# Every eighth weight load behind the first trunk as two transfers of 120 and 8 partitions

### Which function is being tuned?

```python
def _layer(x, conv_buf, mem_k, mem_v, p):
    mo, new_buf, vn = _mixer(_rmsnorm(x, p['g_mix']), conv_buf, p)
    x = x + mo
    x = x + _cross_attn(_rmsnorm(x, p['g_xattn']), mem_k, mem_v, p['w_xq'], p['w_xo'])
    x = x + _peer(_rmsnorm(x, p['g_ffn']), p['w_pq'], p['sub_keys'], p['peer_u'], p['peer_v'])
    return x, new_buf, vn

# in _peer, per row t with its 128 chosen experts ib and gates gb:
        ue = jnp.take(peer_u, ib, axis=0).astype(tb.dtype)
        a = jax.nn.gelu(jnp.einsum('td,ted->te', tb, ue))
        ve = jnp.take(peer_v, ib, axis=0).astype(tb.dtype)
        return jnp.einsum('te,ted->td', gb * a, ve)
```

### Which lines change?

Of the seated units of the second to fourth trunk, those whose seat is a multiple of 8 are loaded by two transfers one behind the other: partitions 0 to 119 and partitions 120 to 127. Both add 16 to the semaphore of the slot, and TensorE waits for the count that has all transfers of the slot so far in it.

```diff
+ROWS_FIRST, APART_EVERY = 120, 8
...
     SEAT = {u: i for i, u in enumerate(seated)}
+    in_two = {u for u in seated if u[0] and SEAT[u] % APART_EVERY == 0}
+    LANDED = {u: 16 * sum(1 + (v in in_two) for v in seated[SEAT[u] % SLOTS:SEAT[u] + 1:SLOTS]) for u in seated}
...
-                sp.dma_start(dst, src).then_inc(apart_in[n] if u in apart_units else unit_in[SEAT[u] % SLOTS], 16)
+                if u in in_two:
+                    sp.dma_start(dst[0:ROWS_FIRST], src[0:ROWS_FIRST]).then_inc(unit_in[SEAT[u] % SLOTS], 16)
+                    sp.dma_start(dst[ROWS_FIRST:P], src[ROWS_FIRST:P]).then_inc(unit_in[SEAT[u] % SLOTS], 16)
+                else:
+                    sp.dma_start(dst, src).then_inc(apart_in[n] if u in apart_units else unit_in[SEAT[u] % SLOTS], 16)
...
-                    pe.wait_ge(unit_in[SEAT[u] % SLOTS], 16 * (SEAT[u] // SLOTS + 1))
+                    pe.wait_ge(unit_in[SEAT[u] % SLOTS], LANDED[u])
```

### What does the profiler show before the change?

How to read it: one execution, slowest core, us unless ns; L and a number is a source line. 1 busy time by engine, 2 the same in 40 slices (tenths; PEclk the granted TensorE clock), 3 DMA queues, 4 the chain that set the end, 5 groups by cost and what they waited for, 6 DMA issues and landing times. The chain is left out here.

```text
span 4236.0 us, 37163 instructions
## 1 busy us (share of the span) xinstructions
PE 3293.2 (78%) x11224; PEld 1960.4 (46%) x11224; DVE 2920.8 (69%) x5930; ACT 1011.8 (24%) x2939; POOL 2567.3 (61%) x2318
## 2 busy tenths in 40 slices
PE   9999989898688688786677679887689657655556
PEld 7866636665455235574354337553445222222211
DVE  2110678986678777888786789987867666576643
ACT  1002321122323221122124420121323222222133
POOL 0000575685566676777676776776667766766665
PEclk9999999999899899887888879897889889888876
DMA  7786899999999999999999999999999999999998
GB/s 290 286 308 236 314 337 373 372 403 407 374 374 388 357 365 385 413 413 410 412 406 382 379 370 377 409 413 406 396 387 389 377 358 367 363 375 374 372 360 334
DMA packets 445838, 1568.51 MB, mean 370 GB/s; under 512 B 41572, under 2 KB 45956, under 8 KB 440008
## 3 DMA queue, kind: packets, MB, share of 16 engines
q0 software_dynamic: 331776, 1208.11, 73.6%
q1 hardware_dynamic: 113864, 358.04, 22.0%
HBM read 1558.76 MB, written 53.36 MB: 381 GB/s over the span
## 5 line engine op out<-in xcount | busy, mean ns | idle before, releaser
L1009 POOL DMA_INDIRECT urow<-in_peer_u_dram,idx x1152 | 1311.3, 1138 | 1116.4 <-DVE idx L1947 437.2
L1009 POOL DMA_INDIRECT vrow<-in_peer_v_dram,idx x1152 | 1253.8, 1088 | 537.3 <-issue 335.0
L1077 PE MATMUL ps<-vrow,diag 128*128 128x512 f32 (+1 forms) x2068 | 1006.2, 709 | 455.7 <-DMA vrow<-in_peer_v_dram,idx 213.2
L1104 PE MATMUL ps<-RH,W 128*128 128x256 f32 (+1 forms) x4544 | 1173.2, 419 | 98.6 <-issue 50.6
L1104 PEld LDWEIGHTS ps<-RH,W 128*128 128x128 f32 x4544 | 888.4, 197 | 389.4 <-issue 121.2
L1813 DVE CUSTOM_DVE_ANT_0 urow<-urow,T 128x1024 f32<-128x1024 f32 x712 | 869.7, 1225 | 196.0 <-DMA urow<-in_peer_u_dram,idx 106.1
L1077 PEld LDWEIGHTS ps<-vrow,diag 128*128 128x128 f32 (+1 forms) x2068 | 352.2, 203 | 1058.9 <-issue 910.9
L1829 DVE SCALAR_TENSOR_TENSOR X<-vrow,wts,X 128x1024 f32<-128x1024 f32 x590 | 760.2, 1288 | 109.7 <-issue 81.3
L1813 DVE CUSTOM_DVE_ANT_0 urow<-urow,ps 128x1024 f32<-128x1024 f32 x376 | 452.2, 1221 | 266.1 <-DMA urow<-in_peer_u_dram,idx 194.3
L1508 ACT ACTIVATE gel<-dots 128x4 f32<-128x4 f32 x288 | 58.9, 204 | 1659.7 <-DVE dots L1813 1198.5
L1526 ACT ACTIVATE diag<-ident,wts 128x128 f32<-128x128 f32 (+1 forms) x645 | 224.6, 372 | 342.6 <-PE ps L1077 161.4
(11 more groups left out here) (271 smaller groups left out, 2317.5 us busy)
## 6 DMA issues: line engine op xcount, KB each, us to landing
W<-pack SPq DMA_DIRECT2D x44, 2048.0 KB
W<-in_w_in_dram SPq DMA_DIRECT2D x32, 2048.0 KB
pack<-in_w_in_dram SPq DMA_DIRECT2D x12, 2048.0 KB, 12.6
urow<-in_peer_u_dram,idx POOLq DMA_INDIRECT x1152
vrow<-in_peer_v_dram,idx POOLq DMA_INDIRECT x1152
W<-in_w_mix_o_dram SPq DMA_DIRECT2D x8, 2048.0 KB
W<-in_w_pq_dram SPq DMA_DIRECT2D x8, 2048.0 KB
W<-in_cache_mem_k_dram SPq DMA_DIRECT2D x8, 2048.0 KB
```

Source lines behind the costliest of these rows:

```text
L1009: return pool.indirect_dma_start(ring[:, slot, :], None, table, bass.IndirectOffsetOnAxis(ap=idx[:, q % TSLOT, e:e + 1], axis=0))
L1077: o = pe.matmul(out, diag[:, pe_turn[m] % NDIAG, 0:rows], vrow[:, m % NV, b * 512:(b + 1) * 512], start=m in pe_first, stop=m in pe_last)
L1104: m = pe.matmul(pf(name), slot(u)[:, k, c % BLK * P:c % BLK * P + P], src[:, k, 0:ncols(name[0] % 2)], start=(k == 0), stop=(k == KC - 1))
```

### How long did it take before?

| | |
|---|---|
| time, median of 3 runs | 4232.15 us (4229.24 to 4232.65) |
| profiled execution, its own time | 4237.83 us |
| span of the profiled execution | 4236.0 us |
| busy: PE / PEld / DVE / ACT / POOL | 3293.2 / 1960.4 / 2920.8 / 1011.8 / 2567.3 us |
| gathers (queue q0, software): MB, share of 16 engines | 1208.11, 73.6% |
| other transfers (q1, hardware): MB, share of 16 engines | 358.04, 22.0% |
| HBM read and written over the span | 381 GB/s |

### Faster or slower?

The edit cost 1.8% of the run time.

| | before | after |
|---|---|---|
| time, median of 8 runs each | 4233.95 us (4224.95 to 4247.9) | 4312.74 us (4298.88 to 4326.88) |
| ratio to before | 1 | 1.0179, interval 1.0158 to 1.02 |
| span of the profiled execution | 4236.0 us | 4316.6 us |
| gathers (q0): share of 16 engines | 73.6% | 73.3% |
| other transfers (q1): share of 16 engines | 22.0% | 22.7% |

The change makes the kernel 78.8 us slower, 6.1 us for each of the 13 loads that are now two transfers. The bytes are the same (1568.51 MB on both pages).

The account below looks back on a forecast made before the run. The prediction took the kernel as bound by DMA transfers, mostly gathers, where the change acts. Of at most 70 us from sparing one engine it took a quarter, 18 us, off the time before, giving 4214 us, range 4170 to 4243.

Parts of the forecast that it names:

- the kernel is bound by transfers there: From 500 us on: DMA engines busy 0.98 to 1.01 of the time at about 390 GB/s, while compute engines have idle time.
- the second issue costs little: SyncE queue, 13 loads from about 500 to 3300 us: 13 more issues on a queue that mostly waits, no byte removed.
- the readers of the weights hardly count: TensorE's weight loads: seldom waited for, 64.1 us and 18.9 us for cached values and keys; gather readers wait 322.5 and 213.2 us.
- the pieces cost little by themselves: At the 13 loads cut in two: no byte removed, 13 issues added, weight loads seldom waited for, so little cost.
- only the shares of the engines count: At the 13 loads: what can count is which engine carries which rows; a gather is done when its slowest engine is.
- the worst case: Another engine as slow as the spared one gets a 16 KB row: 0.67 us a load, 9 us in 13, 4241 us.
- the gain from sparing one engine: 120 partitions on 15 engines spare one its 131 KB: 5.4 us a load, at most 70 us in 13, 18 us taken.
- the number of engines: Experiments' theory C, 13 loads: transfers on fewer than 16 engines cost; cuts at 64 or 112 give 4234 us; no chance given.
- the small piece: Experiments' rival D, 13 loads: eight engines writing eight neighbouring partitions cost; without it 4225 to 4234 us; no chance given.

### Why was the prediction wrong?

**The main cause.** A weight load cut by partitions slows all that the DMA engines carry while it is written, gathers included. In the 24 us from the issue of such a load the core moved 279 GB/s on average, against 398 GB/s for the same 13 units loaded whole; that is up to 93 us of transfer time, and 78.8 us were measured (4312.74 against 4233.95 us). Two transfers cut by columns, each over all 128 partitions, lost nothing beyond the interval (4235.15 against 4230.06 us, ratio 1.0003, 0.9988 to 1.0019). Which partitions go together counts for much: of two kernels that made each of the 13 loads from eight transfers of 16 partitions, the one with neighbouring partitions lost 139.1 us, the one with partitions eight apart 56.9 us.

**What is argued.** The likely reason is that several engines hit the same part of SBUF at once. It isn't shown by itself, since in every run the rows that are read from memory change together with the partitions that are written. The rate fell alike for units whose partitions are read in pieces of 2 KB (261 to 274 GB/s over 24 us), 4 KB (275 to 285) and 16 KB (282 to 290); that speaks against the reading side and doesn't exclude it.

**Right: the kernel is bound by transfers there.** The DMA engines were busy for 0.98 to 1.01 of the time before, from 500 to 3000 us. For that reason a load that holds up the engines is paid for nearly in full: the delay of the kernel after grew from -3.0 us at the first of the 13 loads to 74.5 us at the last, and to 80.6 us at the end.

**Right: the second issue costs little.** The issues stood 0.38 us apart, and the cut by columns, which has as many, lost nothing beyond its interval.

**Not right: that the readers of the weights hardly count.** The prediction took the waits for weight loads as seldom. Its 64.1 and 18.9 us for the cached values and keys count each wait twice, for matmuls and for weight loads of TensorE; yet the matmuls' waits for all weight loads grew from 59.8 to 91.5 us, beside 40 us more for v rows.

**Wrong, the step that failed: that the pieces cost little by themselves and only the shares of the engines count.** The prediction priced a piece by the bytes that it gives each engine, alike wherever they are written, and so put the worst case at 0.67 us a load, 9 us for 13. The loads really cost 6.1 us each, nine times that. With the 120 partitions loaded alone and the other eight left out, which gives no engine more bytes than a whole load does if 15 engines share them, the kernel was still 54.2 us slower.

**Not borne out: the gain from sparing one engine** (at most 70 us, 18 us taken). The small packets that close a transfer are 15 for the 120 partitions and 16 for a whole load, which agrees with 15 engines, so one was spared. No gain showed: with the 120 partitions loaded alone the time rose. Whether that engine was ever the last can't be read off here, since no run spared it without a cut by partitions.

**The rivals.** It isn't the number of engines: cuts at 64 and 112, where each piece has 16, lost 57.9 and 49.7 us. It isn't the small piece alone: with it left out two thirds of the loss stayed; with it come some 25 us more (about 4 us of them for the bytes), for 1/16 of the load.

**With the port map.** The Trainium skill ("SBUF - State Buffer", "Door 1: The DMA port swizzle") gives SBUF 16 ports for transfers: eight groups of four neighbouring partitions lie on eight ports, the next 32 partitions on the same eight, and partitions 64 to 127 on the other eight. If each engine takes a block of neighbouring partitions, one after the other and in step with the rest, the greatest number of engines on one port at each step can be counted. A whole load is taken at 8 steps, with no two engines on one port; blocks of neighbours would make 16 of it, so the count takes it to be dealt out otherwise than the pieces, which no run here shows. An estimate by this map, beside the measured excess:

| load | steps in turn, over the 8 of a whole load | measured, us more a load | us a step |
|---|---|---|---|
| by columns | 0 | 0.4, within the interval | |
| 120 alone | 16 - 8 = 8 | 54.2 / 13 = 4.2 | 0.52 |
| 64 + 64 | 8 + 8 - 8 = 8 | 57.9 / 13 = 4.5 | 0.56 |
| 8 x 16 spread | 8 x 2 - 8 = 8 | 56.9 / 13 = 4.4 | 0.55 |
| 112 + 16 | 14 + 4 - 8 = 10 | 49.7 / 13 = 3.8 | 0.38 |
| 120 + 8 | 16 + 4 - 8 = 12 | 78.8 / 13 = 6.1 | 0.51 |
| 8 x 16 neighbours | 8 x 4 - 8 = 24 | 139.1 / 13 = 10.7 | 0.45 |

The measurements agree with this map roughly: 0.38 to 0.56 us a step. 112 + 16 comes out cheaper than counted, and by their intervals the four cuts at 3.8 to 4.5 us can't be told apart, so the fit rests on 120 + 8 and on the neighbours. Which partitions an engine takes in a piece of 120, 112 or 64 isn't in the trace: that blocks of neighbours go to one engine is argued from the fit. With 16 partitions over 16 engines (16 closing packets to each transfer) no such assumption is needed, one partition falling to each, and there the choice of partitions made 82 us.

### What carries over to other kernels?

Where a kernel is bound by transfers, leave a load into SBUF as one transfer over all 128 partitions, and if it must be two, cut it by columns: this cost nothing that could be measured, while every cut by partitions that was tried cost 3.8 to 10.7 us for each 2 MB. Don't judge such a change by bytes per engine or by the DMA share. A share near 1.0 says that the engines are occupied, not how much they move; read the GB/s beside it, over the few microseconds from the issue.

### What did the runs show of the hardware?

- The DMA engines showed 1.03 to 1.06 busy at 289 GB/s as well as 1.02 at 414 GB/s: packets that take longer count as busy time.
- One load of 2 MB, cut at partition 120, took the whole core from 398 to 279 GB/s for 24 us (mean of 13 loads), and the eight times 16 neighbours took it to 214 GB/s.
- Partitions eight apart made better transfers than neighbours: with 16 partitions to a transfer the core moved 290 GB/s with the first and 235 GB/s with the second (mean of 13 loads, 14 us from the issue).
